# A decoder layer on eight cores: attention's normalization, statistics and one split contraction moved in the order of work

## The chip, the cores and the metric

The kernel runs on the 8 cores of one Trainium2 chip. Each core computes 2 of the 16 batch rows and nothing passes between cores. The metric is the device time of the slowest core in microseconds (us). Before the change it is 2000.44 us, the median of three runs (2000.15 to 2001.31).

## The reference, cut to what matters

```python
h = x * (1 + sc1) + sh1                       # (B, S, 1024), S = 2048
q, k, v, pool_in, ga, gb = split(h @ w_in)    # 768, 768, 768, 1024, 1024, 1024
# A: three dilation groups x 4 heads, window 128 blocks; mixed by softmax denominators
att = sum_g(softmax_g(lse_g) * out_g)         # (B, S, 256)
# B: trailing means over 2/4/8/16 positions minus the token, a 256x256 map per group
pg = concat_g((mean_w(u_g) - u_g) @ w_pool_group_g) * pool_scale
merged = sigmoid(ga) * (att @ w_branch_att) + sigmoid(gb) * (pg @ w_branch_pool)
x = layer_norm(alpha * x + g1 * (merged @ w_out))
h2 = x * (1 + sc2) + sh2
x = layer_norm(alpha * x + g2 * ((silu(h2 @ w_gate) * (h2 @ w_up)) @ w_down))
```

## The kernel before, in words

Everything on the core is held transposed (channels on partitions, tokens along the free dimension). The instruction order on every engine is the order in which the Python code emits operations; semaphore waits are derived from a table of who last wrote or read each piece of memory (`K._waits`). TensorE is PE, VectorE is DVE, ScalarE is ACT; GpSimd (POOL) only issues the weights' DMAs, SyncE (SP) those of x and of the output. PSUM has 8 banks, handed out in rotation by `new_bank`; a bank "held" for statistics is skipped. Weights stream through a ring of six slots, in the order of use; a freed slot is refilled at once.

Work is written as lists of small functions ("units"). `run(units, bg, per)` emits a unit and then `per` entries of a background list `bg`, which is mostly layernorm work for DVE and ACT.

Each batch row (`seq_body`) goes through these stages.

- q, k, v projections (`qk_units`, `v_units`) of the first group: 16 units of PE. For batch 1 the background list left by batch 0 is worked off beside them, two entries a unit.
- Attention in 26 steps (`att_all`). A step emits two `out` groups (L631, whose sums DVE adds into T1 at L660), two `scores` groups (L601; DVE adds the bias at L615, ACT takes Exp at L620) and that step's fill units. The last six steps are filled with pool projections (`p1_proj_units`, 4 units of 16 matmuls 128x256 each; copies L514 on ACT and L519 on DVE in turn) and band matmuls (`p1_band_units`; copies L516 on ACT and L521 on DVE in turn; in the first half the first 16 columns are corrected by DVE at L759).
- Normalization (`norm_units(hp)`, hp 0 and 1, four quarters of 512 tokens each). Per quarter: ACT's Ln (L670) and Exp (L671) of the denominator in place, then DVE's product (L674) into attT. hp 0 is worked off in steps 22 to 25, hp 1 between the last eight band units.
- For each half of 1024 tokens `half_body`: in the second half first the pool branch again (`p1_units`, 32 units, one background entry each); what is left of the background list is emptied; the x loads (`x_loads`, 8 DMAs on SP, into T1); the merge stage (`d1_units`, 16 units). A unit of it is four contractions: gate a (8 matmuls), gate b (8), attention (2, reads attT), pool branch (8, reads the band units' results), called b_b in what follows; then two sigmoids (L1013, L1015), two products (L1017, L1019) and a sum (L1022). Then the output projection, layernorm 1, the FFN in three groups (`f1_unit`: Silu L1082, product L1083; `f2_unit`: contraction over the group's slices, `y_step` L1036).
- Layernorm 2's statistics come from PE: `pair_feed` lets ACT cast and square a piece (L873, L874), `pair_pe` sums them with matmuls (L887). `pair_flush` does the last ones, `pair_moments` (L901, L903) and `pair_rstd` (L909, L911, L914) follow, then `ln2_steps`: centre (L920), scale (L926) on DVE, last pass on ACT (L960) and the output DMA; 17 entries for 512 tokens. `half_body` returns the list for the next stage.
- The last half ends with `closing_group`: both halves of the last FFN group, the second in two quarters of 256 tokens, with statistics beside (L822, L823, L834).

Of the kernel before, what the change touches and what calls it, by code (L numbers as in the profile page):

```python
# [196 lines left out]
def build_program():  # L197
# [28 lines left out]
    with contextlib.ExitStack() as es:  # L226
        k = K(nc, es)
# [435 lines left out]
        def norm_units(hp):  # L663
            out = []
            for q in range(4):
                no, do = hp * 4096 + q * 512, hp * 4096 + 2048 + q * 512

                def f(do=do):
                    dv, ar = aT1.A(do, [[1, 512]]), aT1.R(do, 512)
                    k.op(ACT, lambda: nc.scalar.activation(dv, dv, AF.Ln), reads=ar, writes=ar)  # L670
                    k.op(ACT, lambda: nc.scalar.activation(dv, dv, AF.Exp, scale=-1.0), reads=ar, writes=ar)  # L671

                def f2(no=no, do=do, q=q):
                    k.op(DVE, lambda: nc.vector.tensor_tensor(attT[:, hp, q * 512:(q + 1) * 512], aT1.A(no, [[1, 512]]), aT1.A(do, [[1, 512]]), ALU.mult),  # L674
                         reads=aT1.R(no, 512) + aT1.R(do, 512), writes=[r_attT[hp][q]])
                out += [f, f2]
            return out
# [54 lines left out]

        def p1_band_units(pg_, hf):
            wpool = POOL_W[pg_]
            ui = pg_ % 2
            units = []
            for cc in range(2):
                for tq in range(2):
                    def u(cc=cc, tq=tq):
# [16 lines left out]
                        regs = aT2.R(pc * 1024 + tq * 512, 512)  # L756
                        copy_evac(k.evac_eng(), aT2.A(pc * 1024 + tq * 512, [[1, 512]]), psum[bk][:, :], 1.0 / wpool, [ps_reg[bk]], regs)
                        if hf == 0 and tq == 0:
# [333 lines left out]
        def f2_unit(b, nf, m, c0, slots, free, w=512):  # L1092
            def u():
                sd, mi = slots[m // 2], m % 2
                bk = new_bank()
                mm_group(bk, (0, w), [(wv(sd, kf, mi * 128, 128), actT_ap(kf, c0, w)) for kf in range(nf)],
                         reads=[r_w[sd]] + [r_ for kf in range(nf) for r_ in actT_regs(kf, c0, w)])
                if free:
                    wfree(sd)
                y_step(bk, 1, m, b, c0, w)  # L1100
# [31 lines left out]
        def half_body(b, hf, bg):  # L1132
            t0 = hf * HALF
            last = b == NB - 1 and hf == 1
            if hf == 1:
                run(p1_units(1), bg, 1)
            while bg:
                bg.pop(0)()
            x_loads(b, hf)
            run(d1_units(b, hf))  # L1140
            da, db = d2_units(b)
# [50 lines left out]
            if last:  # L1192
                return closing_group(b, t0, bg)
            return [lambda: None, pair_flush, lambda: pair_moments((b, 2, 1), 1), lambda: pair_rstd((b, 2, 1), 1)] + bg + ln2_steps(b, t0, 512, 512, 1)

# [5 lines left out]
        def closing_group(b, t0, bg):  # L1201
# [14 lines left out]
            units = [f1_unit(b, f0, fl, 1, st) for fl in range(nf)]  # L1216
            units[0]()
            pair_flush()
            pair_moments((b, 2, 0), 0)
            units[1]()  # L1220
            pair_rstd((b, 2, 0), 0)
            bg = ln2_steps(b, t0, 0, 512, 0)
            for u in units[2:]:
                u()
                bg.pop(0)()
                bg.pop(0)()
            for q in range(2):
                c0 = 512 + 256 * q
                for m in range(KC):
                    f2_unit(b, nf, m, c0, slots, False, 256)()  # L1230
                    stats_feed((b, 2, 1 + q), m, c0, 256)
                    if q == 0:
                        if bg:
                            bg.pop(0)()
# [14 lines left out]
        def seq_body(b, bg):  # L1249
# [48 lines left out]
            pj = [p1_proj_units(g, 0) for g in range(4)]  # L1298
            bd = [p1_band_units(g, 0) for g in range(4)]
            nu = norm_units(0)  # L1300
            last = spread(pj[0] + pj[1] + bd[0] + pj[2] + bd[1] + pj[3], 6)
            for i in range(4):
                last[2 + i] = last[2 + i] + nu[2 * i:2 * i + 2]
            att_all(fills + last)
            if b == 0:
                emit_derived2()
            bg = norm_units(1)
            run(bd[2] + bd[3], bg, 1)
            bg = half_body(b, 0, bg)
# [89 lines left out]
```

How the kernel before makes its waits and increments, by code:

```python
    def _waits(self, e, reads, writes):  # L129
        deps = {}
        def add(tok):
            if tok is None:
                return
            tl, v = tok
            if tl is e.tl and e.is_pe:
                return
            if deps.get(tl, 0) < v:
                deps[tl] = v
        for r in reads:
            add(r.w)
        for w in writes:
            add(w.w)
            for tok in w.r.values():
                add(tok)
        for tl, v in deps.items():
            if e.seen.get(tl, 0) < v:
                e.eng.wait_ge(tl.sem, v)
                e.seen[tl] = v
# [9 lines left out]
    def op(self, e, fn, reads=(), writes=()):  # L159
# [2 lines left out]
        self._waits(e, reads, writes)  # L162
        e.tl.cnt += 1
        fn().then_inc(e.tl.sem, 1)
        self._record(e.tl, e.tl.cnt, reads, writes)
# [14 lines left out]
    def dma(self, q, tl, xfers, reads=(), writes=()):  # L180
        if self.dry:
            return
        self._waits(q, reads, writes)
        if tl.cnt and q.seen.get(tl, 0) < tl.cnt:
            q.eng.wait_ge(tl.sem, tl.cnt)
            q.seen[tl] = tl.cnt
        for (o, i) in xfers:
            q.eng.dma_start(out=o, in_=i).then_inc(tl.sem, 16)
            tl.cnt += 16
        self._record(tl, tl.cnt, reads, writes)
# [6 lines left out]
def build_program():  # L197
# [1130 lines left out]
        for lst in (six, oix):  # L1328
            lst[0] = 0
        feed["n"] = 0
        feed["q"] = []
        pfeed["n"] = 0
        pfeed["q"] = []
        stat.clear()
        emit_all()
        for tl in tl_o:
            nc.sync.wait_ge(tl.sem, tl.cnt)
    return nc
```

## Time and profile before

| what | value |
|---|---|
| median of the runs | 2000.44 us |
| the profiled execution's own time | 2002.36 us |
| its span, slowest core (core 2) | 2001.3 us |
| all cores' spans | 1997.6 to 2001.3 us |
| PE busy | 1898.3 us (95%) |
| DVE, ACT, POOL busy | 886.8, 799.0, 139.9 us |
| mean granted TensorE clock | 0.993 |
| share of the chain that ended last | PE 89%, ACT 3%, DVE 3%, DMA 2% |

The span runs from the first to the last instruction on a core. Busy is the time in which the engine had at least one instruction at work. The chain is followed back from the last instruction to what released each step. The granted clock is a share of full speed; the idle time in brackets on a timeline row is that of the engine just before the row, and the name behind the arrow is what ended it.

### The profile page before, as it was taken

The page shows a single profiled execution, that of the slowest core. Times are in us where ns is not written, and L with a number is a line of the kernel's source. Part 1 is how long each engine was busy: PE and PEld are TensorE (multiplying, and loading weights), DVE is VectorE, ACT ScalarE, POOL GpSimd, SP SyncE. Part 2 cuts the span into 40 slices and gives each one's busy share as a digit, 9 for nine tenths or more (in the row PEclk, how much of TensorE's full clock was granted, in tenths as well). Part 3 has the DMA queues.
Part 4 walks back from the last instruction along what each step waited for, and adds up shares of the span by engine and source line. Part 5 has one row for each costly group of instructions (what it writes and reads, how often), then busy time and mean ns, then how long its engine had stood idle before and what let it go on. Part 6 is the DMA issues. An engine that isn't in the chain of part 4 may idle for free.

```text
span 2001.3 us, 33285 instructions; the slowest of 8 cores (1997.6 to 2001.3 us)
## 1 busy us (share of the span) xinstructions
PE 1898.3 (95%) x11644; PEld 994.4 (50%) x11824; DVE 886.8 (44%) x1438; ACT 799.0 (40%) x1391; POOL 139.9 (7%) x268
## 2 busy tenths in 40 slices
PE   0999989999999999999999999999999999999996
PEld 0666754444446544444455675444444564444444
DVE  0446553552324635524266655345332363552326
ACT  0565442651017426410276644256101642651046
POOL 1100000000000000000000000000000000001000
PEclk9999999999999999999999999999999999999998
DMA  9967453444444736557452124444544484449302
GB/s 195 227 115 128 96 137 64 74 65 74 84 77 89 204 64 116 85 116 159 73 112 58 27 50 110 82 66 67 88 75 73 85 197 88 75 66 155 64 1 85
DMA packets 60113, 193.48 MB, mean 97 GB/s; under 512 B 6960, under 2 KB 9008, under 8 KB 58672
## 3 DMA queue, kind: packets, MB, share of 16 engines
q0 software_dynamic: 38016, 136.20, 40.0%
q1 hardware_dynamic: 21936, 55.14, 8.8%
q8 instruction: 99, 1.62, 0.3%
q14 instruction: 62, 0.51, 0.1%
HBM read 300.24 MB, written 18.87 MB: 159 GB/s over the span
## 4 chain that ended last, share of the span: by engine, by line
PE 89%; ACT 3%; issue 3%; DVE 3%; DMA 2%; DVEq 0%; POOL 0%; ACTq 0%; SPq 0%; POOLq 0%
PE ps L379 80%; PE ps L1122 3%; PE ps L631 2%; PE ps L834 1%; DMA T<-xT 1%; PE ps L1126 1%; PE ps L601 1%; DMA wring<-w_ada 1%; DVE T L920 1%; DVE T L1036 1%; PE ps L746 1%; PE ps L887 0%; DVE T L926 0%; PE ps L422 0%; DVE T L660 0%
## 5 line engine op out<-in xcount | busy, mean ns | idle before, releaser
L379 PE MATMUL ps<-T,wring 128*128 128x512 bf16 (+1 forms) x4584 | 1013.8, 376 | 9.0 <-DVE T L1083 2.3
L379 PEld LDWEIGHTS ps<-T,wring 128*128 128x128 bf16 x4672 | 455.3, 98 | 546.2 <-issue 14.4
L379 PE MATMUL ps<-hT,wring 128*128 128x512 bf16 x1730 | 399.7, 381 | 25.2 <-ACT hT L475 14.5
L1082 ACT ACTIVATE sg_t<-ps 128x512 f32<-128x512 f32 x176 | 104.0, 596 | 538.0 <-PE ps L379 532.1
L1083 DVE TENSOR_TENSOR T<-ps,sg_t 128x512 bf16<-128x512 f32 x176 | 121.0, 691 | 413.5 <-PE ps L379 377.6
L1036 DVE SCALAR_TENSOR_TENSOR T<-ps,GA,T 128x512 f32<-128x512 f32 (+1 forms) x264 | 193.8, 734 | 208.2 <-PE ps L379 202.2
L379 PEld LDWEIGHTS ps<-hT,wring 128*128 128x128 bf16 x1792 | 172.5, 98 | 224.9 <-issue 28.7
L379 PE MATMUL ps<-wring,hT 128*128 128x256 bf16 x1792 | 208.4, 278 | 4.9 <-DVE T L660 4.1
L379 PEld LDWEIGHTS ps<-wring,hT 128*128 128x128 bf16 x1792 | 184.0, 109 | 28.7 <-issue 6.4
L620 ACT ACTIVATE T<-T 128x256 bf16<-128x256 f32 (+1 forms) x232 | 107.3, 478 | 85.6 <-DVE T L615 81.6
L1013 ACT ACTIVATE sg_t<-ps 128x512 f32<-128x512 f32 x64 | 38.2, 597 | 184.3 <-PE ps L379 184.2
L1017 DVE TENSOR_TENSOR t_t<-ps,sg_t 128x512 f32<-128x512 f32 x64 | 44.3, 692 | 143.6 <-PE ps L379 133.8
L615 DVE TENSOR_TENSOR T<-ps,bias_t 128x256 f32<-128x256 f32 (+1 forms) x232 | 103.0, 498 | 4.5 <-PE ps L601 0.3
L926 DVE TENSOR_TENSOR T<-T,st_t 128x512 f32<-128x512 f32 (+1 forms) x136 | 88.5, 656 | 18.7 <-ACT st_t L854 7.2
L660 DVE TENSOR_TENSOR T<-ps,T 128x512 f32<-128x512 f32 x64 | 68.3, 1072 | 59.9 <-PE ps L631 56.9
L920 DVE TENSOR_TENSOR T<-T,st_t 128x512 f32<-128x512 f32 (+1 forms) x136 | 88.3, 652 | 0.0
L1019 DVE TENSOR_TENSOR t_t<-ps,sg_t 128x512 f32<-128x512 f32 x64 | 44.2, 691 | 60.2 <-PE ps L379 60.2
L822 ACT CAST ybs_t<-T 128x512 bf16<-128x512 f32 (+1 forms) x80 | 45.7, 572 | 54.7 <-DVE T L1036 53.7
L960 ACT ACTIVATE T<-T,prm 128x512 f32<-128x512 f32 (+1 forms) x72 | 54.7, 763 | 29.2 <-DVE T L926 28.7
L932 ACT ACTIVATE T<-T,B,G 128x512 bf16<-128x512 f32 x64 | 51.1, 811 | 36.5 <-DVE T L926 36.5
L1015 ACT ACTIVATE sg_t<-ps 128x512 f32<-128x512 f32 x64 | 38.2, 597 | 65.8 <-PE ps L379 65.8
L1122 PE MATMUL ps<-T,wring 128*128 128x512 bf16 x280 | 63.7, 379 | 0.4
(103 smaller groups left out, 1241.1 us busy)
## 6 DMA issues: line engine op xcount, KB each, us to landing
wring<-w_gate POOLq DMA_DIRECT2D x40, 512.0 KB, 6.4
wring<-w_up POOLq DMA_DIRECT2D x40, 512.0 KB, 7.0
T<-xT SPq DMA_DIRECT2D x32, 512.0 KB, 7.9
wring<-w_down POOLq DMA_DIRECT2D x32, 512.0 KB, 7.2
T<-xT SPq DMA_DIRECT2D x14, 1024.0 KB, 11.3
outT<-T SPq DMA_DIRECT2D x56, 256.0 KB, 4.2
wring<-w_ada POOLq DMA_DIRECT2D x24, 512.0 KB, 11.8
wring<-w_pi POOLq DMA_DIRECT2D x16, 512.0 KB, 5.5
```

Of the source, the lines that this page charges most:

```text
L379: fns = [lambda lhsT=lhsT, rhs=rhs, i=i: nc.tensor.matmul(psum[bank][:, cols[0]:cols[1]], lhsT, rhs, start=(i == 0), stop=(i == n - 1)) fo ...
L615: k.op(DVE, lambda tmp=tmp, src=src, bsrc=bsrc: nc.vector.tensor_tensor(tmp, src, bsrc, ALU.add), reads=[ps_reg[sbk[e_]], r_const], writes ...
L620: k.op(ACT, lambda pt=pt, tmp=tmp: nc.scalar.activation(pt, tmp, AF.Exp), reads=treg, writes=preg)
L660: k.op(DVE, lambda: nc.vector.tensor_tensor(dst, src, dst, ALU.add), reads=[ps_reg[ob]] + aregs, writes=aregs)
L920: k.op(DVE, lambda: nc.vector.tensor_tensor(yap, yap, st_t[:, 2 + 2 * si, 0:w], ALU.subtract), reads=yreg + [r_st[2 + 2 * si]], writes=yreg)
L926: k.op(DVE, lambda: nc.vector.tensor_tensor(yap, yap, st_t[:, 1 + 2 * si, 0:w], ALU.mult), reads=yreg + [r_st[1 + 2 * si]], writes=yreg)
L932: k.op(ACT, lambda: nc.scalar.activation(h2ap(m, tt), aT1.A(yoff, [[1, 512]]), AF.Identity, bias=sc(B2, m, b), scale=sc(G2, m, b)), reads= ...
L960: k.op(ACT, lambda: nc.scalar.activation(yap, yap, AF.Identity, bias=prm[:, 3, m:m + 1], scale=prm[:, 2, m:m + 1]), reads=yreg + [r_const] ...
L1036: k.op(DVE, lambda: nc.vector.scalar_tensor_tensor(ydst, psum[bk][:, 0:w], GA[:, gsel, m, b:b + 1], ydst, ALU.mult, ALU.add), reads=[ps_re ...
L1082: k.op(ACT, lambda: nc.scalar.activation(sg_t[:, si, :], psum[bg][:, :], AF.Silu), reads=[ps_reg[bg]], writes=[r_sg[si]])
L1083: k.op(DVE, lambda: nc.vector.tensor_tensor(actT_ap(fl, tt * 512, 512), psum[bu][:, :], sg_t[:, si, :], ALU.mult), reads=[ps_reg[bu], r_sg ...
L1122: k.group([lambda bk=bk, sl=sl, fo=fo: nc.tensor.matmul(psum[bk][:, :], wv(sl, kk, fo, 128), h2ap(kk, tt), start=(kk == 0), stop=False)], ...
```

## The change

1. `norm_units` returns pairs (Ln and Exp; product) instead of a flat list. For hp 0 the product of a quarter is emitted one attention step after its Ln and Exp; the fourth quarter's product goes behind the second of the last eight band units.
2. Of hp 1, quarters 0 and 1 stay between the band units (two Ln/Exp behind units 1 and 3, the products behind 4 and 5); quarters 2 and 3 are emitted behind the first two units of the first half's merge stage, two entries each. The x loads come after these two units.
3. The copies of band units of pool groups 2 and 3 in the first half are all on DVE.
4. The list that `half_body` returns begins with four empty entries instead of one.
5. `f2_unit` emits its contraction as two groups, all but the last slice and the last slice, each with its own waits.
6. In `closing_group` the flush and moments come after two f1 units instead of one and the rstd after three instead of two; the layernorm's entries follow from the fourth unit on; in the first quarter one and two entries are taken in turn instead of one.

```diff
--- before.py
+++ after.py
@@ -673,7 +673,7 @@
                 def f2(no=no, do=do, q=q):
                     k.op(DVE, lambda: nc.vector.tensor_tensor(attT[:, hp, q * 512:(q + 1) * 512], aT1.A(no, [[1, 512]]), aT1.A(do, [[1, 512]]), ALU.mult),
                          reads=aT1.R(no, 512) + aT1.R(do, 512), writes=[r_attT[hp][q]])
-                out += [f, f2]
+                out.append((f, f2))
             return out
 
         def att_all(fills):
@@ -730,7 +730,7 @@
                 units.append(u)
             return units
 
-        def p1_band_units(pg_, hf):
+        def p1_band_units(pg_, hf, eng=None):
             wpool = POOL_W[pg_]
             ui = pg_ % 2
             units = []
@@ -754,7 +754,7 @@
                                 mm(s_ * 128, 16, tau - 1, 1, False, True)
                         k.group(fns, reads=[aU[ui], r_uh[pg_], r_bands], writes=[ps_reg[bk]])
                         regs = aT2.R(pc * 1024 + tq * 512, 512)
-                        copy_evac(k.evac_eng(), aT2.A(pc * 1024 + tq * 512, [[1, 512]]), psum[bk][:, :], 1.0 / wpool, [ps_reg[bk]], regs)
+                        copy_evac(eng or k.evac_eng(), aT2.A(pc * 1024 + tq * 512, [[1, 512]]), psum[bk][:, :], 1.0 / wpool, [ps_reg[bk]], regs)
                         if hf == 0 and tq == 0:
                             k.op(DVE, lambda: nc.vector.tensor_tensor(
                                 aT2.A(pc * 1024, [[1, 16]]), psum[bk][:, 0:16], corr_t[:, pg_, :], ALU.mult),
@@ -1093,8 +1093,10 @@
             def u():
                 sd, mi = slots[m // 2], m % 2
                 bk = new_bank()
-                mm_group(bk, (0, w), [(wv(sd, kf, mi * 128, 128), actT_ap(kf, c0, w)) for kf in range(nf)],
-                         reads=[r_w[sd]] + [r_ for kf in range(nf) for r_ in actT_regs(kf, c0, w)])
+                for k0, k1 in ((0, nf - 1), (nf - 1, nf)):
+                    k.group([lambda kf=kf: nc.tensor.matmul(
+                        psum[bk][:, 0:w], wv(sd, kf, mi * 128, 128), actT_ap(kf, c0, w), start=(kf == 0), stop=(kf == nf - 1)) for kf in range(k0, k1)],
+                        reads=[r_w[sd]] + [r_ for kf in range(k0, k1) for r_ in actT_regs(kf, c0, w)], writes=[ps_reg[bk]], inc=(k1 == nf))
                 if free:
                     wfree(sd)
                 y_step(bk, 1, m, b, c0, w)
@@ -1134,10 +1136,14 @@
             last = b == NB - 1 and hf == 1
             if hf == 1:
                 run(p1_units(1), bg, 1)
+            d1 = d1_units(b, hf)
+            if hf == 0:
+                run(d1[:2], bg, 2)
+                d1 = d1[2:]
             while bg:
                 bg.pop(0)()
             x_loads(b, hf)
-            run(d1_units(b, hf))
+            run(d1)
             da, db = d2_units(b)
             ca, cb = ln1_steps(b, 0), ln1_steps(b, 1)
             run(da)
@@ -1191,7 +1197,7 @@
                                 bg.pop(0)()
             if last:
                 return closing_group(b, t0, bg)
-            return [lambda: None, pair_flush, lambda: pair_moments((b, 2, 1), 1), lambda: pair_rstd((b, 2, 1), 1)] + bg + ln2_steps(b, t0, 512, 512, 1)
+            return [lambda: None] * 4 + [pair_flush, lambda: pair_moments((b, 2, 1), 1), lambda: pair_rstd((b, 2, 1), 1)] + bg + ln2_steps(b, t0, 512, 512, 1)
 
         def closing_loads(f0):
             def mk(q, src):
@@ -1215,12 +1221,13 @@
                 pair_feed((b, 2, 0), m, 0)
             units = [f1_unit(b, f0, fl, 1, st) for fl in range(nf)]
             units[0]()
+            units[1]()
             pair_flush()
             pair_moments((b, 2, 0), 0)
-            units[1]()
+            units[2]()
             pair_rstd((b, 2, 0), 0)
             bg = ln2_steps(b, t0, 0, 512, 0)
-            for u in units[2:]:
+            for u in units[3:]:
                 u()
                 bg.pop(0)()
                 bg.pop(0)()
@@ -1230,7 +1237,7 @@
                     f2_unit(b, nf, m, c0, slots, False, 256)()
                     stats_feed((b, 2, 1 + q), m, c0, 256)
                     if q == 0:
-                        if bg:
+                        for _ in range(min(len(bg), 1 + m % 2)):
                             bg.pop(0)()
                     else:
                         if m == 1:
@@ -1296,16 +1303,20 @@
                     merged += extra[len(extra) * i // 8:len(extra) * (i + 1) // 8]
                 fills += spread(merged, 4)
             pj = [p1_proj_units(g, 0) for g in range(4)]
-            bd = [p1_band_units(g, 0) for g in range(4)]
+            bd = [p1_band_units(g, 0, DVE if g > 1 else None) for g in range(4)]
             nu = norm_units(0)
             last = spread(pj[0] + pj[1] + bd[0] + pj[2] + bd[1] + pj[3], 6)
             for i in range(4):
-                last[2 + i] = last[2 + i] + nu[2 * i:2 * i + 2]
+                last[2 + i].append(nu[i][0])
+                if i < 3:
+                    last[3 + i].append(nu[i][1])
             att_all(fills + last)
             if b == 0:
                 emit_derived2()
-            bg = norm_units(1)
-            run(bd[2] + bd[3], bg, 1)
+            n1 = norm_units(1)
+            tail = bd[2] + bd[3]
+            run(tail, [n1[0][0], nu[3][1], n1[1][0], n1[0][1], n1[1][1]], 1)
+            bg = [n1[2][0], n1[3][0], n1[2][1], n1[3][1]]
             bg = half_body(b, 0, bg)
             return half_body(b, 1, bg)
 
```

## Rows read from the trace of the kernel before

**Rows 1.** The page's first part: busy us (share of the span) xinstructions.

```profile
PE 1898.3 (95%) x11644; PEld 994.4 (50%) x11824; DVE 886.8 (44%) x1438; ACT 799.0 (40%) x1391; POOL 139.9 (7%) x268
```

**Rows 2.** Waits of PE: for whom, us in total, times, longest us.

```profile
PE ps L887 <- ACT t_t L874: 5.1, 2, 3.5
PE ps L379 <- DVE T L660: 4.1, 2, 2.1
PE ps L379 <- DVE T L1083: 2.3, 2, 1.2
PE ps L379 <- DVE st_t L909: 1.7, 1, 1.7
PE ps L887 <- ACT ybs_t L874: 1.7, 1, 1.7
```

**Rows 3.** Timeline, 1208 to 1232: start us, us, engine, line [idle before <-releaser].

```profile
1209.53 0.69 DVE L519 CAST u_t<-ps 128x512 bf16<-128x512 f32 x1 [2.80 <-PE ps L379]
1211.34 0.63 ACT L671 ACTIVATE T<-T 128x512 f32<-128x512 f32 x1
1212.07 0.69 DVE L674 TENSOR_TENSOR attT<-T 128x512 bf16<-128x512 f32 x1 [1.85 <-ACT T L671]
1213.86 8.81 PE L379 MATMUL ps<-wring,hT 128*128 128x256 bf16 x64 [2.03 <-DVE T L660]
```

**Rows 4.** Stretches of PE: from:to us, PE busy (x), granted clock, DMA.

```profile
1022.00:1024.00 2.00, 0.00 (x0) 1.00 0.92 168
1214.00:1217.50 3.50, 3.50 (x20) 0.54 0.92 243
```

**Rows 5.** Chain of waits, 1160 to 1245: start us, us, what.

```profile
1212.68 1.05 DVE T L660
1213.86 8.83 PE ps L379 x64
```

**Rows 6.** Timeline, batch 1, band units and first merge unit.

```profile
1222.51 1.40 PE L746 MATMUL ps<-bands_t,u_t 128*128 128x128 bf16 x30
1231.48 1.89 PE L379 MATMUL ps<-T,wring 128*128 128x512 bf16 x8 [1.02 <-DVE T L759]
```

**Rows 7.** Timeline, batch 0, the same place.

```profile
266.98 0.17 DVE L438 TENSOR_SCALAR A<-modT 128x16 f32<-128x16 f32 x1
268.38 0.18 DVE L445 TENSOR_SCALAR GA<-modT 128x16 f32<-128x16 f32 x1
269.25 4.87 PE L379 MATMUL ps<-hT,wring 128*128 128x512 bf16 x15 [2.69 <-ACT T L670]
274.39 1.89 PE L379 MATMUL ps<-T,wring 128*128 128x512 bf16 x8
```

**Rows 8.** Timeline, merge stage of batch 0's second half.

```profile
671.34 1.28 ACT L1013 ACT_TABLE_LOAD   x1
672.63 0.60 ACT L1013 ACTIVATE sg_t<-ps 128x512 f32<-128x512 f32 x1
674.38 1.89 PE L379 MATMUL ps<-hT,wring 128*128 128x512 bf16 x8
```

**Rows 9.** Timeline, start of batch 1.

```profile
1024.77 0.84 PE L887 MATMUL ps<-ybs_t,onesm 128*64 128x512 bf16 x6 [3.46 <-ACT t_t L874]
1055.50 4.91 DVE L615 TENSOR_TENSOR T<-ps,bias_t 128x512 f32<-128x512 f32 x8
```

**Rows 10.** Timeline, closing group.

```profile
1966.15 2.78 PE L379 MATMUL ps<-T,wring 128*128 128x256 bf16 x24 [1.13 <-DVE T L1083]
1967.29 0.48 DVE L1036 SCALAR_TENSOR_TENSOR T<-ps,GA,T 128x256 f32<-128x256 f32 x1
1968.29 0.48 DVE L1036 SCALAR_TENSOR_TENSOR T<-ps,GA,T 128x256 f32<-128x256 f32 x1
```

**Rows 11.** Timeline of POOL's queue, 1190 to 1290: an issue of weights.

```profile
1246.86 0.53 POOL L188 DMA_DIRECT2D wring<-w_ga  x1 [23.11 <-PE ps L379]
```

## The prediction

> **What bounds the kernel now.** Read the page's busy times first: TensorE (PE) has work for 1898.3 of 2001.3 us [rows 1]. So a change pays only where it closes a gap of PE. The view of waits, for PE alone, says which gaps there are and what ended each [rows 2]: apart from the start (weights and x arriving, which the diff doesn't touch), gaps behind the stats group L887, behind L660, behind L1083 and behind L909 are what the edits aim at, some 15 us together. The timeline then shows why each gap ends when it does [rows 3]. The granted clock, by stretches, comes last: after the gap before 1213.86 PE ran 3.5 us at a mean of 0.54, that is at 1.2 GHz instead of 2.4 for nearly all of it [rows 4], so this gap costs twice.
>
> **The change, part by part.** Batch 1 is worked out; batch 0 has the same pattern.
>
> *1. Products a step later.* In step 24 of attention VectorE finishes L519, started 1209.53, and then holds the product L674 for ScalarE's Exp of the same step until 1212.07, idle for 1.85 us; L660 stands behind it, and PE's next group waits for the bank that the first L660 frees, 2.03 us [rows 3]. With the product of the step before in its place, nothing is waited for: L519 at 1209.53, L674 at 1210.13, L660 at 1210.74 (two operations in a row start 0.61 apart, 1212.07 to 1212.68), done after 1.05, PE 0.13 later as now: 1211.92 instead of 1213.86 [rows 3, 5]. Gain 1.94. PE gets there at about 1211.8, so it hardly waits, and I take it that the half clock behind the gap goes too: 3.5 x 0.46 = 1.6, by the chain 8.83 us for the 64 matmuls against 7.1 at full clock, take 1.7 [rows 4, 5]. Pool projection 3 thus ends 3.65 us sooner (bounds: 0, if something else holds L660, to 3.7).
>
> *2. The tail: eight band units, their copies all on VectorE, five normalization pieces between.* Let T0 be the start of these units (1222.51). What counts is the merge stage's fourth contraction (pool branch, 8 matmuls), which needs the last correction L759 and starts at 1231.48, T0 + 8.97 [rows 6]. Now the bound is ScalarE, alternating Ln, Exp, copy. Afterwards it is VectorE: L519 at T0 + 0.35, then up to the seventh unit seven copies and four products at 0.60, and four corrections that wait for their copy. Six dependent operations of 0.17 start 0.28 apart in batch 0 (266.98 to 268.38 for five of them), so a wait for one's own result adds 0.11 [rows 7]: copy plus correction is 0.69 + 0.10 + 0.08 = 0.87. The sum is 0.35 + 0.60 (L519) + 4 x 0.60 (products) + 3 x 0.60 + 4 x 0.87 (copies) = 8.6, and with the correction's own length and the signal 8.86. Gain 0.1. Only the cover changes: the copies leave ScalarE, and VectorE is full. In batch 0 six small operations of emit_derived2 stand in the same queue, 1.58 us [rows 7]: T0 + 10.45. There PE starts the stage late today (2.69 idle) and at half clock; T0 is 269.25 less the 2.69 and 3.06 of band units, 263.50, and b_b starts at 274.39, T0 + 10.9 [rows 7]: gain 0.45. Parts 1 and 2: 3.65 + 0.1 and 3.65 + 0.45, **7.9 us**. The new wait at b_b is 1.8 to 2.2 us, one piece. Bounds of part 2: -2 (that wait brings half clock) to +2 (VectorE not in the way), per batch.
>
> *3. Half of hp 1's normalization in the merge stage.* Two Ln/Exp pairs behind unit 0's sigmoids add two table loads, 1.28 us each [rows 8], and four operations of 0.63. ScalarE then reaches unit 1's sigmoids some 0.7 us after their banks are full; those banks are wanted two units later. Covered by PE; nothing. The x loads go behind two units on the SP queue; nothing else stands in it, and the merge stage hides them (16 units; one is 26 matmuls, 8 of them in 1.73 us and a tail of 0.16 [rows 8], so 5.6). Cover gone: see the slower rival.
>
> *4. Stats flush three visits later.* Three places. In both batches, entering the second half, PE waits 1.7 us for the squares (the 1.7 rows, and 5.1 less 3.5) [rows 2]; three pool units more (four take 7.1 us) hide it. But the list now has 38 entries for 32 units, six are emptied ahead of the merge stage instead of three, and these add VectorE's scale, centre, scale, 0.79 + 0.60 + 0.79 = 2.2 us. ScalarE's last output pass waits for them and the sigmoid table load stands behind it. Today the load is at 671.34, the sigmoid 672.63, done 673.2, and its bank is wanted by unit 2 at 674.38 [rows 8]: slack 1.15, so with 2.2 more (and the signal) about 1.1 us of new wait. Net 0.6 each, **1.2 us** (bounds 0 to 3.4). The Trainium skill's page "ScalarE: Activation LUTs", section "What ACT_TABLE_LOAD costs", puts a switch of table set at about 2.66 us with a drain, and would have this wait 1.4 us longer, the sum 2.8 us smaller. The row behind that: the sigmoid starts 1.29 us after the load does [rows 8]; the trace shows no drain, and I keep the row.
> Between batches PE waits 3.46 us for the flush [rows 9]. The flush comes two work units later (two visits each), 8 matmuls or 1.73 us each: just all of it goes. Behind it VectorE runs layernorm nearly without a break to attention's first L615 at 1055.50, which PE waits for [rows 9]. Its start doesn't move; it loses one copy (0.6) and the idle of 1.8 it had waiting for PE, so L615 comes 2.65 sooner: **2.65 us** (bounds 0.5 to 3.46).
>
> *5. Split contraction.* Only where a contraction directly follows the last product of its own half: the closing group, twice (2.3 us) [rows 2]. The first: 7 of 8 matmuls (1.5 us) cover 1.19: gain 1.19. The second, the 1.13 us gap before 1966.15 [rows 10]: 7 narrow ones cover 0.76, but see 6. Elsewhere another unit stands between; 0.
>
> *6. Closing group's order.* Held bank: the third f1 unit no longer gets the stats bank (in the rotation it is skipped), so the 1.74 us behind L909 goes [rows 2]. But seven list entries instead of five are left for the quarter behind 1966.15, and there VectorE starts the first y step at 1967.29 and works without a break for four units, 1.0 us per unit against PE's 1.09 [rows 10]. Two more operations, one dependent, make it late by 1.3; PE's stats follow. Walking both queues through I get the first unit of the last quarter 1.05 later, which eats 0.76 and more. Parts 5 and 6: 1.19 + 1.74 - 1.05 = **1.9 us** (bounds 1 to 3.7).
>
> Sum: 7.9 + 1.2 + 2.65 + 1.9 = 13.65 us. The profiled execution took 2002.36 (span 2001.3, 1.1 around it), 1.9 above the median of the runs, 2000.44; its waits are the same ones, so the time is 2000.44 - 13.65 = 1986.8.
>
> **Rivals.**
> *All covers hold*: no new wait at unit 2 (+2.2), attention's start not held by VectorE (+0.8), the closing quarter absorbs its two operations (+1.8): gain 18.5, 1982.0. For it: each is a queue walked; against: VectorE has no gap in the closing quarter.
> *The clock*: half clock is met in batch 0 and 1 behind b_b's new wait (2 x 1.7): gain 10.3, 1990.2; and if the old ones stay as well (2 x 1.7), 6.8, 1993.6. For it: gaps of 2.03 and 2.69 us were followed by half clock [rows 3, 4, 7]. Against: the 3.46 us gap was not, nor were the 1.7 us ones [rows 4, 9]. The Trainium skill, "TensorE: Matmul & The Clock Gate" (Part 1), says that the chip watches recent activity on a schedule that is not tied to the kernel's own work, which would let the same wait fall on either side; the trace agrees.
> *It doesn't do what it says*: PE at 1211.9 finds another bank not free (one behind ScalarE's copies of the band units), and step 24 gains nothing: 13.65 - 7.3 = 6.3, 1994.2. The queues speak against it: pool projection 3's first bank is L660's own.
> *VectorE takes ScalarE's place at the tail*: copies from PSUM and corrections run 2 to 3 us longer per batch than the sum says and the six emptied entries hold two units instead of one: gain under 4, about 1997.4, no change to be told.
> *Slower*: the eight x loads (4 MB) now start when the merge stage's weight stream does. That stage's third set of weights is asked for at 1246.86 [rows 11] and, by no wait of PE for it, in time; it is wanted 8 units after the stage's start (1226.6, that is 1231.48 less 4.9), near 1272. It decides from 25 us between issue and landing on, and each further us costs one in both batches; at 34 us the loss is 18, net +4.5, 2005. Against: today's loads overlap the same stream and PE waits for no weights there.
>
> **How the numbers follow.** Forecast 0.46, all covers 0.14, clock 0.19, doesn't do what it says 0.07, VectorE in its place 0.08, slower 0.06. A measurement here tells a change from none at about 0.2%, 4 us. Faster: 0.86; within: 0.08; slower: 0.06. The range leaves out the last two and the far edge of the first: 1981.5 to 1995.5; the forecast's own is 1984 to 1990.
>
> **What would show it.** Right: no L674 wait for L671 in steps 23 to 25; pool projection 3 of batch 1 in 7.1 us at full clock; L887 waits gone; b_b waiting some 2 us for VectorE in the first merge unit; a new wait of about 1 us at the merge stage's third unit in second halves, for ScalarE; no wait for L909; VectorE without a gap in the closing quarter. Wrong, if half clock is met at new places, if the waits return in full at the next bank, or if PE waits for weights in the merge stage.

## The result and the profile after

The changed kernel takes 1994.99 us (median of 8 runs), the kernel before 2001.49 in the same comparison: ratio 0.9969, 95% interval 0.9956 to 0.9981, that is 6.2 us less with an interval of 3.8 to 8.8. The forecast was 1986.8, a gain of 13.65: the sign is right, the size less than half of it. In a few executions here and below the cores of one die ran at a lower granted clock and took longer; the ratios leave these out, and of e8's trace cores 0 to 3 alone are read. The profiled execution has a span of 1994.0 us, on core 2 as before.

The page's first part, as [rows 1]: PE has the same work.

```profile
PE 1900.0 (95%) x11644; PEld 992.7 (50%) x11824; DVE 891.2 (45%) x1446; ACT 800.4 (40%) x1387; POOL 139.8 (7%) x268
```

The waits of PE, to be laid beside [rows 2] (for whom, us in total, times, longest us):

```profile
PE ps L379 <- DVE T L759: 5.7, 3, 2.4
PE ps L834 <- ACT ybs_t L822: 3.4, 5, 1.5
PE ps L379 <- ACT T L516: 2.8, 2, 1.4
PE ps L601 <- DVE T L615: 2.5, 1, 2.5
PE ps L379 <- ACT sg_t L1013: 1.2, 2, 0.6
PE ps L379 <- DVE T L660: 0.2, 1, 0.2
```

All five waits of [rows 2] are gone or down to 0.2 us; the change does what it says. In their place stand four others: the last band correction L759 in the first merge unit of each batch (1.0 us in all before, on this core), a band copy L516 in the second halves, the first L615 of batch 1 (0.5 before), and a sigmoid. The statistics of the last quarter, L834, wait 3.4 us where they waited 2.5. To see what each stage kept, take the start of the same VectorE instruction at the end of each stage in both traces, on each core, less the difference at the first L615 (which removes the start). The table has the median of the 8 cores up to each place, and from line to line the difference:

| stage | forecast | measured |
|---|---|---|
| batch 0, attention, tail, first merge unit | 4.1 | 2.1 |
| batch 0, merge stage to second half's merge stage | 0.6 | -0.4 |
| between the batches, to the end of attention 1's phases | 2.65 | 0.6 |
| batch 1, last steps of attention, tail, first merge unit | 3.75 | 3.6 |
| batch 1, second half | 0.6 | -0.2 |
| closing group | 1.9 | 1.9 |
| sum | 13.6 | 7.7 |

The 7.7 us are those of the median core in one execution of each kernel; the slowest cores' spans differ by 7.3, and the runs give 6.2.

Where the rows of after answer to those of before, batch 1's tail first (timeline: start us, us, engine, line [idle before <-releaser]); this is [rows 3] and [rows 6] again:

```profile
1208.27 7.15 PE L379 MATMUL ps<-wring,hT 128*128 128x256 bf16 x64
...
1210.53 0.71 DVE L674 TENSOR_TENSOR attT<-T 128x512 bf16<-128x512 f32 x1
...
1215.25 1.40 PE L746 MATMUL ps<-bands_t,u_t 128*128 128x128 bf16 x30
1223.89 0.17 DVE L759 TENSOR_TENSOR T<-ps,corr_t 128x16 bf16<-128x16 f32 x1
1224.21 2.82 PE L379 MATMUL ps<-T,wring 128*128 128x512 bf16 x8 [2.01 <-DVE T L759]
```

L674 waits for nothing, pool projection 3 starts without a wait and takes 7.15 us where it took 8.81. The fourth contraction starts at T0 + 8.96, a tenth from the forecast, and without a gain. But the wait is 2.01 us in one piece, and on this core half clock (1.2 GHz instead of 2.4) comes behind it. Batch 0:

```profile
257.28 1.40 PE L746 MATMUL ps<-bands_t,u_t 128*128 128x128 bf16 x30
261.66 3.40 PE L379 MATMUL ps<-hT,wring 128*128 128x512 bf16 x15 [1.32 <-DVE T L759]
268.10 2.45 PE L379 MATMUL ps<-T,wring 128*128 128x512 bf16 x8 [2.39 <-DVE T L759]
270.35 4.78 PE L379 MATMUL ps<-hT,wring 128*128 128x512 bf16 x16
```

T0 + 10.82 (10.9 before, [rows 7]). The 16 matmuls behind it take 4.78 us; on a core without half clock there (cores 1, 4 and 6) they take 3.62, and the 8 of the contraction itself 1.89 instead of 2.45. The stretches on core 2, as [rows 4], here for all engines (from:to, us, busy PE, PEld, DVE, ACT, POOL, then the granted clock, the DMA share, GB/s):

```profile
238.60:242.00 3.40, 3.21 (x18) 2.14 (x19) 3.06 (x6) 1.59 (x4) 0.00 (x0) 0.50 0.02 5
269.30:272.70 3.40, 3.40 (x10) 1.18 (x8) 1.39 (x2) 0.45 (x1) 0.00 (x0) 0.50 0.67 252
1050.90:1054.30 3.40, 3.05 (x10) 1.03 (x11) 3.40 (x7) 3.40 (x7) 0.00 (x0) 0.50 0.99 312
1208.20:1215.40 7.20, 7.13 (x68) 6.43 (x69) 5.62 (x9) 3.27 (x7) 0.00 (x0) 1.00 0.65 148
1225.00:1228.40 3.40, 3.40 (x10) 1.21 (x8) 1.38 (x3) 1.72 (x3) 0.00 (x0) 0.50 0.95 310
```

The half clock of 1214 [rows 4] has gone, but stretches at 1.2 GHz stand behind three of the new waits. The third is between the batches, where [rows 9] had a wait of 3.46 us:

```profile
1020.55 0.84 PE L887 MATMUL ps<-ybs_t,onesm 128*64 128x512 bf16 x6
1049.82 4.91 DVE L615 TENSOR_TENSOR T<-ps,bias_t 128x512 f32<-128x512 f32 x8
1051.25 0.61 PE L601 MATMUL ps<-T 64*128 64x256 bf16 x4 [2.51 <-DVE T L615]
```

PE no longer waits for the flush, and then waits 2.51 us for L615. Second half of batch 0, beside [rows 8]:

```profile
662.05 1.89 PE L379 MATMUL ps<-T,wring 128*128 128x512 bf16 x8 [1.41 <-ACT T L516]
669.41 0.60 ACT L1013 ACTIVATE sg_t<-ps 128x512 f32<-128x512 f32 x1
670.16 3.61 PE L379 MATMUL ps<-hT,wring 128*128 128x512 bf16 x16 [0.61 <-ACT sg_t L1013]
```

Two waits, 2.0 us, where the forecast had one of 1.1.

### The profile page after: what moved, and what is told of

Its sections match the earlier page's. It is cut to its first block, busy times and chain, and to the rows that moved or that the text cites. A ratio compares the mean times of both kernels' runs of the same rounds, so it can differ in the third digit from the quotient of the medians.

```text
span 1994.0 us, 33277 instructions; the slowest of 8 cores (1990.1 to 1994.0 us)
## 1 busy us (share of the span) xinstructions
PE 1900.0 (95%) x11644; PEld 992.7 (50%) x11824; DVE 891.2 (45%) x1446; ACT 800.4 (40%) x1387; POOL 139.8 (7%) x268
## 4 chain that ended last, share of the span: by engine, by line
PE 90%; DVE 3%; issue 3%; DMA 2%; ACT 2%; DVEq 0%; POOL 0%; ACTq 0%; SPq 0%; POOLq 0%
PE ps L379 66%; PE ps L1097 15%; PE ps L1124 2%; PE ps L631 2%; PE ps L834 1%; DMA T<-xT 1%; PE ps L1128 1%; PE ps L601 1%; DVE T L920 1%; DMA wring<-w_ada 1%; DVE T L926 1%; PE ps L887 1%; DVE T L521 0%; PE ps L746 0%; DVE T L1036 0%
## 5 line engine op out<-in xcount | busy, mean ns | idle before, releaser
L379 PE MATMUL ps<-T,wring 128*128 128x512 bf16 x3138 | 709.6, 380 | 10.8 <-DVE T L759 4.4
L1082 ACT ACTIVATE sg_t<-ps 128x512 f32<-128x512 f32 x176 | 103.9, 596 | 535.6 <-PE ps L379 529.7
L1097 PE MATMUL ps<-T,wring 128*128 128x512 bf16 (+1 forms) x1446 | 308.8, 370 | 1.9 <-DVE T L1036 0.5
L1013 ACT ACTIVATE sg_t<-ps 128x512 f32<-128x512 f32 x64 | 38.2, 597 | 179.0 <-PE ps L379 177.4
L615 DVE TENSOR_TENSOR T<-ps,bias_t 128x256 f32<-128x256 f32 (+1 forms) x232 | 103.0, 499 | 4.5 <-PE ps L601 0.3
L660 DVE TENSOR_TENSOR T<-ps,T 128x512 f32<-128x512 f32 x64 | 68.4, 1074 | 59.9 <-PE ps L631 56.9
```

The source lines that it names most:

```text
L379: fns = [lambda lhsT=lhsT, rhs=rhs, i=i: nc.tensor.matmul(psum[bank][:, cols[0]:cols[1]], lhsT, rhs, start=(i == 0), stop=(i == n - 1)) fo ...
L615: k.op(DVE, lambda tmp=tmp, src=src, bsrc=bsrc: nc.vector.tensor_tensor(tmp, src, bsrc, ALU.add), reads=[ps_reg[sbk[e_]], r_const], writes ...
L660: k.op(DVE, lambda: nc.vector.tensor_tensor(dst, src, dst, ALU.add), reads=[ps_reg[ob]] + aregs, writes=aregs)
L1082: k.op(ACT, lambda: nc.scalar.activation(sg_t[:, si, :], psum[bg][:, :], AF.Silu), reads=[ps_reg[bg]], writes=[r_sg[si]])
L1097: k.group([lambda kf=kf: nc.tensor.matmul(psum[bk][:, 0:w], wv(sd, kf, mi * 128, 128), actT_ap(kf, c0, w), start=(kf == 0), stop=(kf == nf ...
```

## The experiments

Each time is a median, each ratio and its 95% interval come from a comparison with the kernel before on the same chip. The first four share a chip, the next four another, the last three a third, and the kernel before took 2001.2, 2001.7 and 2003.6 us there; so what follows compares experiments of different groups by their ratios. e1, e2, e4 and e6v start from the changed kernel, e3 from the kernel before; e5, e6 and the later ones have e1's copies.

**e1: copies alternate again.**

```diff
-bd = [p1_band_units(g, 0, DVE if g > 1 else None) for g in range(4)]
+bd = [p1_band_units(g, 0, None) for g in range(4)]
```

> The changed kernel with one edit taken back: the PSUM copies of pool groups 2 and 3 alternate between ScalarE and VectorE again. Theory 1 (the tail): the wait of the first merge unit for the last correction L759 (2.0 to 2.4 us in the changed kernel) and the half clock behind it come from all eight copies standing in VectorE's queue. With four of them on ScalarE, which has only three Ln/Exp pairs there, the last correction is done at T0 + 7.2 instead of T0 + 8.96 and PE arrives at T0 + 7.05: the wait falls to under 0.6 us in both batches, and on cores that had half clock there it is gone (1.7 us each). Expected 2 to 5 us below the changed kernel, about 1991. Rival (the wait is ScalarE's Ln/Exp work, whoever copies): the wait stays at 2 us or grows and the time is within 1 us of the changed kernel or above it.

1992.16 us, ratio 0.9952 [0.9940, 0.9964]. The merge stage's fourth contraction starts at T0 + 8.42 in batch 0 (changed kernel 10.82) and T0 + 8.72 in batch 1 (8.96), the same on all cores to 0.02 us. Core 0, batch 0:

```profile
258.59 1.40 PE L746 MATMUL ps<-bands_t,u_t 128*128 128x128 bf16 x30
262.48 3.40 PE L379 MATMUL ps<-hT,wring 128*128 128x512 bf16 x15 [0.84 <-ACT T L670]
267.00 1.89 PE L379 MATMUL ps<-T,wring 128*128 128x512 bf16 x8 [0.69 <-DVE T L759]
268.72 3.62 PE L379 MATMUL ps<-hT,wring 128*128 128x512 bf16 x16
```

The time, 3.4 us below the changed kernel by the ratios, is within the 2 to 5 expected. The waits are not: I had them under 0.6 us, with the last correction at T0 + 7.2, and they are 0.69 in batch 0 and 0.89 in batch 1, each behind another of 0.6 to 0.95 us at the start of the unit, which is put down to ScalarE's L670 on two cores in batch 0 and on all in batch 1. That ScalarE now sets the end is e6's question. But the wait is in two short pieces, and no core has half clock behind them, where five of eight had it in the changed kernel (near 269) and three (near 1224). In batch 0 the six operations of emit_derived2 stand in VectorE's queue with the copies; taking four copies away is worth 2.4 us and the clock there, 0.24 and the clock in batch 1. So all copies on VectorE was the wrong side for batch 0.

**e2: one empty entry ahead of the flush.**

```diff
-return [lambda: None] * 4 + [pair_flush, ...
+return [lambda: None] * 1 + [pair_flush, ...
```

> The changed kernel with one empty entry instead of four ahead of the flush (35 entries instead of 38 for 32 visits). Theory 2: the three further entries are what makes the first L615 of batch 1's attention late, and the half clock at 1051 follows that wait. So here the wait for the flush returns between the batches (3.5 us) and at the second half (1.7 us per batch), but the first L615 comes about 2 us sooner, PE's wait for it falls from 2.5 to 0.5 us with full clock behind it, the wait for b_b in the second halves falls from 1.4 to 0.2 us and the one at the third merge unit from 0.6 us to nothing. Sum: +3.5 - 2.0 - 1.5 between the batches, +1.7 - 1.2 - 0.6 per second half: 0 to 1 us from the changed kernel. Rival (the flush's place is worth what was forecast for it, 3.85 us): 3 to 4 us above the changed kernel.

1995.97 us, ratio 0.9969 [0.9957, 0.9981]: as the changed kernel, so the later flush with its emptied entries was worth nothing. The trace (core 5) has the parts as theory 2 said: the flush wait back, the waits for L615 and L516 small.

```profile
1020.24 1.49 PE L887 MATMUL ps<-ybs_t,onesm 128*64 128x512 bf16 x6 [3.46 <-ACT t_t L874]
1053.95 0.40 PE L601 MATMUL ps<-T 64*128 64x256 bf16 x4 [0.51 <-DVE T L615]
662.50 1.89 PE L379 MATMUL ps<-T,wring 128*128 128x512 bf16 x8 [0.23 <-ACT T L516]
```

Not foreseen: the wait of 3.46 us was followed by half clock on seven of the eight cores here (on two in the kernel before, on four in e3).

**e3: products a step later, alone, on the kernel before.**

```diff
-out += [f, f2]
+out.append((f, f2))
...
-last[2 + i] = last[2 + i] + nu[2 * i:2 * i + 2]
+last[2 + i].append(nu[i][0])
+if i < 3:
+    last[3 + i].append(nu[i][1])
...
-bg = norm_units(1)
-run(bd[2] + bd[3], bg, 1)
+bg = [nu[3][1]] + [f_ for pr_ in norm_units(1) for f_ in pr_]
+bd[2][0]()
+bg.pop(0)()
+run((bd[2] + bd[3])[1:], bg, 1)
```

> The kernel before with one edit alone: the products L674 of head pair 0 run one attention step later than their Exp (the last one behind the first band unit of the tail); copies, hp 1's pieces, flush, contraction and closing group are those of before. Theory 4: this alone removes the wait for L660 (2.03 us) and the half clock behind it (1.7 us) in each batch, 3.65 us to the start of the tail in batch 1 and about as much in batch 0, and what is left there is not eaten by the tail: 6 to 7.3 us below the kernel before. Rival (ScalarE ends the tail whenever it starts, so what is gained ahead of it is waited for at b_b): 0 to 2.5 us below, with a b_b wait of 2 us or more.

1994.65 us, ratio 0.9965 [0.9952, 0.9977]: 7.0 us, as much as the whole change, by one edit. By stages: 5.6 in batch 0 (the wait and two half clocks gone), 3.7 in batch 1, where the forecast had 3.65 for part 1. In batch 0 the tail is worth a look: with the order of before in it, the fourth contraction starts at T0 + 8.86, not at the 10.9 of the kernel before, and not at the 10.82 of the changed one. Of the 9.2 it lost 2.0 where it touched nothing, at the start of batch 0's second half: a wait for the squares, 1.7 us before, is 2.04 on core 0 (2.04 to 2.07 on all), and half clock follows it on six cores (the stretch on core 0 below it, columns as above):

```profile
624.24 0.78 PE L887 MATMUL ps<-t_t,onesm 128*64 128x512 bf16 x4 [2.04 <-ACT ybs_t L874]
```

```profile
624.60:628.00 3.40, 3.40 (x19) 1.81 (x14) 0.69 (x1) 0.67 (x2) 0.00 (x0) 0.50 0.21 77
```

**e4: closing group in the order of before, contraction split.** The edit takes back the three hunks of closing_group.

> The changed kernel with the closing group's order of before (flush behind the first unit, one list entry per visit in the first quarter); the split contraction stays. Theory (the closing parts came out as forecast, 1.9 us in sum): the wait for L909 returns (1.74 us) and the last quarter comes 1.05 to 1.4 us sooner relative to the quarter before it, so 0.3 to 0.7 us above the changed kernel, not to be told in the times, read from the traces. Rival (the last quarter's delay comes from the split contraction or from something else than the two more entries): 1.7 us above.

1996.36 us; the comparison's interval is too wide to tell it from anything (ratio 0.9995, 0.9956 to 1.0034). The traces tell: the closing group gains 1.14 us over the kernel before, with the new order 1.91. The L909 wait of 1.7 is back, and the last quarter starts 1.13 us sooner relative to the third, as expected.

**e5: the flush later by real entries**, on e1.

```diff
-return [lambda: None] * 4 + [pair_flush, ..., pair_rstd] + bg + ln2_steps(...)
+return bg[:4] + [pair_flush, ..., pair_rstd] + bg[4:] + ln2_steps(...)
```

> Copies alternating as in e1, and the later flush kept by other means: ahead of it stand the first four real entries of the layernorm list instead of four empty ones, so that the list has 34 entries for 32 visits and two are emptied instead of six. Theory 2 (the empty entries, not the later flush, are what costs): against e1 the first L615 of batch 1 comes 2 us sooner, PE's wait for it falls from 2.5 to about 0.5 us and the half clock at 1049 goes, 2 to 3.7 us; in the second halves the wait for b_b (1.4 us) and the one for the sigmoid (0.6 us) go, 1 to 2 us each. In sum 4 to 6 us below e1, about 1987. Rival (VectorE is behind there whatever the order, because it has no gap from 1037 on): within 1 us of e1.

1985.96 us, ratio 0.9919 [0.9903, 0.9935], 6.6 below e1 by the ratios; 4 to 6 were expected. On core 7 the flush costs 0.36 and L615 nothing:

```profile
1017.05 0.84 PE L887 MATMUL ps<-ybs_t,onesm 128*64 128x512 bf16 x6 [0.36 <-ACT t_t L874]
1043.52 4.91 DVE L615 TENSOR_TENSOR T<-ps,bias_t 128x512 f32<-128x512 f32 x8
1044.85 0.61 PE L601 MATMUL ps<-T 64*128 64x256 bf16 x8
```

No core has half clock there (six in e1). Against e1 it is 2.8 us up to the first L615 and 4.3 with the half clock behind it, in each second half 0.8: the sigmoid wait is gone, the one of 1.41 for L516 is not, against the expectation. In the closing group, which takes its entries from a list too, e5 gives 0.55 us back. Theory 2 is shown by e2 and e5 together: it was not the place of the flush but the four idle visits, which pushed further entries to the end of the list, to be emptied there in one block (six where the kernel before has three).

**e6 and e6v: hp 1's second piece to the merge stage**, once with alternating copies, once with all on VectorE.

```diff
-run(tail, [n1[0][0], nu[3][1], n1[1][0], n1[0][1], n1[1][1]], 1)
-bg = [n1[2][0], n1[3][0], n1[2][1], n1[3][1]]
+run(tail, [n1[0][0], nu[3][1], n1[0][1]], 1)
+bg = [n1[1][0], n1[2][0], n1[3][0], n1[1][1], n1[2][1], n1[3][1]]
...
-run(d1[:2], bg, 2)
+run(d1[:2], bg, 4)
```

> Copies alternating as in e1; the Ln, Exp and product of hp 1's second piece go from the tail to the merge stage, behind unit 0's sigmoids, with those of the third and fourth. Theory 1b (in e1 ScalarE ends the tail: three Ln/Exp pairs and four copies): a pair and a product less bring the last correction from T0 + 8.7 to about T0 + 7.5, so both short waits of the first merge unit (0.95 and 0.9 us) go or halve: 1 us per batch, 2 us below e1 in sum, and nothing lost later, since unit 1's sigmoids have their banks free for two units. Rival (the merge stage is no cover any more: the product is late for unit 1 or the sigmoids are late for unit 2): a new wait of PE at the second or third merge unit of 1 us or more, no gain.

> The same move of hp 1's second piece, but with the band copies all on VectorE as in the changed kernel. If VectorE's own queue sets the last correction (theory 1), only the product's 0.6 us goes: b_b at T0 + 8.4 instead of 8.96, the wait falls from 2.0 to about 1.4 us in batch 1 and from 2.4 to 1.8 in batch 0, and the half clock behind may go with it (1.7 us each): 1 to 4 us below the changed kernel. If ScalarE's pairs set it whoever copies, it falls as in e6, to T0 + 7.7 or sooner.

e6 1988.41 us, ratio 0.9933 [0.9915, 0.9951], 3.8 below e1 by the ratios where 2 were expected; e6v 1991.60, 0.9948 [0.9934, 0.9963]. From the start of the tail to the fourth contraction, us:

| | batch 0 | batch 1 |
|---|---|---|
| before | 10.9 | 8.97 |
| e3 (order of before) | 8.86 | 8.86 |
| changed kernel | 10.82 | 8.96 |
| e1 | 8.42 | 8.72 |
| e6v | 10.2 | 8.36 |
| e6 | 7.56 | 7.67 |

With the copies on VectorE only the product's 0.6 us comes off; with them dealt out, a pair less on ScalarE is worth 0.86 and 1.05. That is more than the 0.6 us of the product that left VectorE with the pair, so each form was at one engine's limit: theory 1 holds for VectorE in the changed kernel, and 1b for ScalarE in e1. The new wait of the rival is not there: PE waits nowhere else in the merge stage. Core 0 of e6, batch 1:

```profile
1210.47 1.40 PE L746 MATMUL ps<-bands_t,u_t 128*128 128x128 bf16 x30
1217.55 0.17 DVE L759 TENSOR_TENSOR T<-ps,corr_t 128x16 bf16<-128x16 f32 x1
1218.14 1.89 PE L379 MATMUL ps<-T,wring 128*128 128x512 bf16 x8
```

**e7: e5 and e6 together.**

> e5 and e6 together. If both theories hold their gains add, since they lie in different stages: 6 to 8 us below e1, about 1985. If either has only moved a wait, the sum shows the better one alone.

1983.61 us, ratio 0.9907 [0.9891, 0.9923]: by the ratios 9.0 below e1, the sum of 6.6 and 3.8 but for 1.4.

**e8: no entry behind the last three pool units**, on e7.

```diff
-run(p1_units(1), bg, 1)
+pu = p1_units(1)
+run(pu[:-3], bg, 1)
+run(pu[-3:])
...
-if hf == 0:
-    run(d1[:2], bg, 4)
-    d1 = d1[2:]
+run(d1[:2], bg, 4 if hf == 0 else 3)
+d1 = d1[2:]
```

> e7 with one more edit: in the second halves the last three of the 32 pool units are followed by no list entry; what is left (five entries instead of two) runs behind the first two merge units, ahead of the x loads. Theory: the wait of the first merge unit for the last band copy L516 (1.4 us, in both batches, unchanged from the changed kernel to e7) comes from the copies standing behind layernorm's output passes L960 on ScalarE, which wait for VectorE. Without entries there it falls to under 0.5 us: 1 us per batch, 2 us below e7 in sum. Rival (the output passes now stand ahead of the sigmoids of units 1 and 2): the wait moves to the third merge unit, within 0.5 us of e7.

Ratio 0.9885 [0.9866, 0.9905], lowest run 1979.98 us. On cores 0 to 3 each second half gains 1.5 us over e7, where 1 was expected, and no wait comes up at the third merge unit. So the 1.41 us came from a copy on ScalarE standing behind output passes that wait for VectorE; here they are in the changed kernel, ahead of the wait at 662.05:

```profile
660.50 0.81 ACT L960 ACTIVATE T<-T,prm 128x512 f32<-128x512 f32 x1 [0.70 <-DVE T L926]
661.22 0.57 ACT L516 ACTIVATE T<-ps 128x512 bf16<-128x512 f32 x1
```

**e9: one entry per visit in the closing quarter**, on e7.

```diff
-for _ in range(min(len(bg), 1 + m % 2)):
+if bg:
     bg.pop(0)()
```

> e7 with one entry per visit, instead of one and two by turns, in the closing group's third quarter (seven entries, eight visits). If the last quarter is late (1.1 and 0.35 us against the kernel before) because VectorE has two entries at some visits, it comes 0.5 to 1 us sooner; if VectorE's sum of work there is what counts, it is the same within 0.2 us. Read from the trace; too small for the times.

1983.70 us, as e7 in the times. In the traces all eight cores start the last quarter 1.36 to 1.37 us sooner relative to the quarter before it, more than expected. The visits of e7 (core 0), then of e9:

```profile
1951.98 0.87 DVE L1036 SCALAR_TENSOR_TENSOR T<-ps,GA,T 128x256 f32<-128x256 f32 x2
1953.93 1.03 PE L1097 MATMUL ps<-T,wring 128*128 128x256 bf16 x8
1955.08 0.49 DVE L1036 SCALAR_TENSOR_TENSOR T<-ps,GA,T 128x256 f32<-128x256 f32 x1 [1.57 <-PE ps L834]
```

```profile
1951.27 1.04 PE L1097 MATMUL ps<-T,wring 128*128 128x256 bf16 x8
1952.36 1.04 PE L1097 MATMUL ps<-T,wring 128*128 128x256 bf16 x8
```

In e7 the contraction groups come at uneven distances and VectorE is idle for 1.57 us after having been late; in e9 they come 1.09 apart. With seven entries in both, the delay is no price of the number of entries but of two at every other visit. In the changed kernel it is 1.08 us, close to the 1.05 of the forecast, against the kernel before.

**e10: e8 and e9, the best version.**

> Both edits on e7: the sum of the two, 1 to 3 us below e7 if both theories hold, about 1981.5.

1979.36 us, ratio 0.9880 [0.9863, 0.9897]: 24 us below the kernel before and by the ratios 17.8 below the changed one. Against e7 it is 5.4 by the ratios, more than the 1 to 3 expected, and 3.0 for the median core of the traces. Core 0, second half of batch 0 and between the batches, without any of the waits above:

```profile
656.94 1.89 PE L379 MATMUL ps<-T,wring 128*128 128x512 bf16 x8
1041.49 4.91 DVE L615 TENSOR_TENSOR T<-ps,bias_t 128x512 f32<-128x512 f32 x8
1042.82 0.61 PE L601 MATMUL ps<-T 64*128 64x256 bf16 x8
```

By stages against the kernel before, as in the first table: 6.9, 2.1, 5.0, 4.4, 1.8, 3.0.

## Why the prediction was right in sign and wrong in size

Of the 13.65 us, 7.7 are in the traces. Step 4 misses 3.85 of the rest, the tail of batch 0 with the clock behind it 2.0.

*Step 1, products a step later (3.65 in each batch)*: right, in all its terms. Pool projection 3 starts without a wait and takes 7.15 us at full clock, and e3 has 3.6 us at the start of batch 0's tail and 3.7 in batch 1. It carries the change: by itself (e3) it gives 7.0 us, the whole change 6.2.

*Step 2, the tail*: T0 + 8.96 against 8.86 and T0 + 10.82 against 10.45, so the queues were walked nearly rightly. Two things failed. The sentence "The new wait at b_b is 1.8 to 2.2 us, one piece" was left without a price; it stood in the rival on the clock instead. In batch 0 the median core has gained 3.65 us at T0, 3.6 at the contraction and 2.1 behind it: half clock takes 1.7 us from each of five cores. And the wait was taken for harmless since it only took the place of another. In batch 0 that was the wrong comparison, for the 10.9 of the kernel before held a stretch of half clock itself (it starts between 265.0 and 268.8 on all eight cores) that step 1 already takes away: e3, with the old order, is at 8.86. All copies on VectorE lost 2.0 us against that, and e6 shows that 3.3 us (batch 0) and 1.3 (batch 1) were to be had. That batch 1 comes to 3.6 against 3.75 is in part luck: the median core has gained 4.4 at T0, since the stretches of half clock near 1195 lie otherwise than before, and then loses 0.8 where three cores of eight, core 2 among them, have half clock behind the wait.

*Step 3, half of hp 1 in the merge stage*: nothing, as said; e6 puts a third pair there, and PE waits for none of it.

*Step 4, the flush*: the step that failed most, 3.85 us forecast and nothing left of it by the stages (0.6, less 0.4 and 0.2). Between the batches I wrote "its start doesn't move" of VectorE's run to L615 and counted one copy and 1.8 us of idle as gain, 2.65 (0.6 and 1.8 are only 2.4; no row has the rest). But VectorE catches up with PE near 1037 (it waits 0.81 us for PE there, and twice 0.20), so what it had gained before was void, and the entries left at the end of the list then came as one block: from 1045.03 to L615 at 1049.82 seven operations of layernorm without a copy between them. L615 came 1.46 us sooner, PE 3.46, so the wait grew from 0.5 to 2.5, with half clock on six cores. In the second halves the 1.7 us were gained, and 2.0 lost: I found the wait for the sigmoid (0.6 measured, 1.1 forecast) and missed the one for L516 (1.41), since I looked for what stands behind the output passes at the merge stage's sigmoids and not at the pool units' copies before them. e5 and e8 take the two causes away one after the other.

*Steps 5 and 6*: 1.91 against 1.9, but the sum is better than its terms. The third quarter begins 3.34 us sooner, where 1.19 and 1.74 were added up, 2.93; the last one loses 1.08 to it, as forecast (1.05), and 0.35 more by its end, which was not. That 0.4 more and 0.35 less cancel is luck.

Among the rivals the clock has the mechanism: 1990.2, or 1993.6 "if the old ones stay as well". Half clock came behind new waits, in three places instead of two, while the old stretches at 1211 and 252 went. The argument against it, that the 3.46 us gap was not followed by half clock, was read from core 2 alone; in the same trace it was followed on cores 3 and 6. The number nearest to the measured one, 1994.2, belongs to "It doesn't do what it says", and that is refuted: for L660 the projections wait 0.2 us in all. So is the slower case: no wait for weights or x in the merge stage. "VectorE takes ScalarE's place" was right in direction for batch 0 and for the emptied entries, not in its size at the tail.

The Trainium skill, "TensorE: Matmul & The Clock Gate" (Part 1), has the clock watched on a schedule not tied to the kernel's own work. The traces agree: the wait of 2.5 us for L615 stands in five kernels (the changed one, e1, e4, e6, e6v) and was followed by half clock on 6, 6, 3, 6 and 1 of 8 cores, 22 of 40; the flush wait of 3.5 us (before, e2, e3) on 2, 7 and 4 of 8. In the first merge unit a wait of 2.0 to 2.4 us (changed kernel, e2, e4, e6v) was followed by it in 23 of 56 cases. No wait of up to 1.5 us in the merge stage was, nor any of the 64 of 1.7 us at the start of a second half (before, e2, e3) or for L909. How much a wait of 2 us or more costs here beyond itself is therefore a chance of about one in two for up to 1.7 us, and my sum had it at none for new waits and sure gain for old ones. Short waits are not safe everywhere: in attention's last steps PE waits some 0.4, 0.8 and 0.6 us within 4 us, and half clock follows near 239 on 75 of the 100 cores traced in all kernels here, and near 1190 on 65.

Open: why the same wait is followed by half clock on some cores and executions and not on others, and what would take the half clock out of attention's last steps. Neither was tried. Nor is it shown why the wait for the squares grew in e3.

## What to carry to other kernels

When a wait goes, follow each queue past the next place where its engine catches up with the bound engine: gains ahead of that place are void, and everything that was put off comes behind it in one block. Delay a consumer by putting other real work ahead of it, not by empty slots. Where two engines share a short stage, count both queues for each dealing out of the work and look at the wait that is left: in the merge stage here two pieces below 1 us cost only themselves, while one of 2 us or more had half clock behind it in some two cases of five and is to be priced with it. When a first edit takes away a wait, compare the second with what the first leaves, not with the old trace, and read the clock on every core before saying what a wait doesn't do.

## What was not expected of the hardware

A stretch of half clock came where nothing had been edited: in e3 the wait for the squares at batch 0's second half went from 1.7 to 2.04 us, and six cores lost 2.0 us there, 0.35 by the wait and 1.7 by the clock. And a difference of 5 us between the cores of one execution came from such stretches alone: in e1, core 2 has a span of 1985.5 and core 0 of 1990.5, with 3.4 and 13.6 us at half clock between the start and the end group.
